# Where ScalarE rounds the weights of the third unit ahead

**Profiler page.** How to read it: one execution, slowest core, us unless ns; L and a number is a source line. 1 busy time by engine, 2 the same in 40 slices (tenths; PEclk the granted TensorE clock), 3 DMA queues, 4 the chain that set the end, 5 groups by cost and what they waited for, 6 DMA issues and landing times. The chain is left out here.

```text
span 309.0 us, 5530 instructions; the slowest of 8 cores (305.6 to 309.0 us)
## 1 busy us (share of the span) xinstructions
PE 288.0 (93%) x2274; PEld 273.8 (89%) x2274; DVE 226.7 (73%) x280; ACT 171.4 (55%) x257; POOL 77.4 (25%) x67
## 2 busy tenths in 40 slices
PE   0889978899999999999989989999999999899996
PEld 0669967698989898989879989999999999899995
DVE  0276099999897988896769765968787787697631
ACT  1203332765667386947658666757575757665500
POOL 1100000000000000003730036777778685300000
PEclk9988899899999999999998999999999999999999
DMA  6999761974757756566674738494959596789100
GB/s 132 263 319 311 264 256 41 347 219 164 243 216 248 235 199 215 194 212 222 249 274 140 269 136 290 188 333 176 338 189 332 206 325 216 274 258 348 30 12 19
DMA packets 12690, 68.75 MB, mean 223 GB/s; under 512 B 1892, under 2 KB 3704, under 8 KB 4728
## 3 DMA queue, kind: packets, MB, share of 16 engines
q1 hardware_dynamic: 12664, 68.39, 64.4%
HBM read 67.49 MB, written 0.90 MB: 221 GB/s over the span
## 5 line engine op out<-in xcount | busy, mean ns | idle before, releaser
L728 DVE TENSOR_TENSOR w_parts<-raw,w_parts 128x2048 fp32r<-128x2048 f32 x57 | 134.9, 2372 | 0.0
L573 ACT ACTIVATE w_parts<-raw 128x2048 fp32r<-128x2048 f32 x57 | 108.9, 1912 | 11.2 <-PE banks L370 6.5
L368 PE MATMUL banks<-x_parts,w_parts 128*128 128x288 f32 x352 | 87.5, 343 | 1.0 <-DVE whole L767 0.9
L368 PE MATMUL banks<-xn_parts,w_parts 128*128 128x292 f32 x320 | 82.0, 347 | 1.0 <-DVE q_raw L780 0.9
L370 PE MATMUL banks<-x_parts,w_parts 128*128 128x144 f32 x352 | 80.9, 230 | 0.0
L370 PE MATMUL banks<-xn_parts,w_parts 128*128 128x146 f32 x320 | 74.0, 231 | 0.0
L368 PEld LDWEIGHTS banks<-x_parts,w_parts 128*128 128x128 f32 x352 | 66.3, 188 | 1.5 <-issue 1.2
L370 PEld LDWEIGHTS banks<-x_parts,w_parts 128*128 128x128 f32 x352 | 67.5, 192 | 0.0
L368 PEld LDWEIGHTS banks<-xn_parts,w_parts 128*128 128x128 f32 x320 | 60.8, 190 | 4.2 <-issue 3.6
L370 PEld LDWEIGHTS banks<-xn_parts,w_parts 128*128 128x128 f32 x320 | 61.9, 193 | 0.1
L368 PE MATMUL banks<-hid_parts,w_parts 128*128 128x288 f32 x176 | 43.1, 340 | 1.2 <-DVE hid_parts L855 1.2
(11 more groups left out here) (126 smaller groups left out, 275.8 us busy)
## 6 DMA issues: line engine op xcount, KB each, us to landing
raw<-in_w SPq DMA_DIRECT2D x62, 1024.0 KB, 6.4
x<-in_x SPq DMA_DIRECT2D x4, 274.0 KB, 7.8
raw<-in_w SPq DMA_DIRECT2D x4, 256.0 KB, 9.4
out_y<-y SPq DMA_DIRECT2D x8, 72.0 KB, 2.1
keys_s<-in_cache_k SPq DMA_DIRECT2D x1, 128.0 KB
cache_v<-in_cache_v SPq DMA_DIRECT2D x1, 128.0 KB
out_k_own<-keys SPq DMA_DIRECT2D x1, 128.0 KB, 7.2
out_v_own<-v SPq DMA_DIRECT2D x1, 128.0 KB, 5.2
```

Of the source, the lines that this page charges most:

```text
L368: pe.matmul(out[:, 0:2 * width], block_of(n, i, 0), parts[:, k, :, :].rearrange("p e c -> p (e c)"), start=first, stop=last, skip_group_ch ...
L573: act.activation(w_parts[:, m % SLOTS, 0, :], raw[:, n % RAW, :], ACT.Copy).then_inc(w_hi, 1)
L728: dve.tensor_tensor(w_parts[:, m % SLOTS, 1, :], raw[:, n % RAW, :], w_parts[:, m % SLOTS, 0, :].bitcast(F32), ALU.subtract).then_inc(w_lo, 1)
```

**Timings so far.**

| | before |
|---|---|
| time, median of 3 runs (lowest, highest) | 319.71 us (312.07, 322.13) |
| the profiled execution's own time | 310.73 us |
| its span on the slowest core | 309.0 us |
| TensorE busy | 288.0 us (93%) |
| VectorE busy | 226.7 us (73%) |
| ScalarE busy | 171.4 us (55%) |
| GpSimd busy | 77.4 us (25%) |
| DMA, mean over the span | 221 GB/s |

**Task.**

```python
xn = rms_norm(x, norm_mix_w)
h, gb, gc, q, k, v, g_conv, g_attn = split(xn @ w_in)
u = gc * h
cy = gb * causal_conv(u, conv_w)                        # three taps
ay = sliding_window_attention(rms_norm(q), rms_norm(k), v, sinks)
x = x + (sigmoid(g_conv) * cy + sigmoid(g_attn) * ay) @ w_out
xn = rms_norm(x, norm_ffn_w)
x = x + (silu(xn @ w_gate) * (xn @ w_up)) @ w_down
```

**Change tried.** In ScalarE's loop over all steps ahead of the down projection, the rounding of unit n+3 (`split_hi`) moves from the head of the step to behind `read(n)`. The loop of the down projection keeps its order.

```diff
             for n in range(U_DOWN):
                 if n == U_OUT:
                     merged_high(PAIRS - 1)
+                between(2 * n)
+                read(n)
                 for m in split_at(n, SLOTS - 1):
                     split_hi(m)
-                between(2 * n)
-                read(n)
                 if n == U_Q:
```

**Effect.** Slower: a run takes 5.2% more time than it did.

| | before | after |
|---|---|---|
| time, median | 315.89 us (4 runs) | 327.89 us (4 runs, 327.31 to 328.16) |
| ratio, 95% interval | | 1.0517 (1.0482 to 1.0553) |
| span, slowest core of the profiled execution | 309.0 us | 325.5 us |
| TensorE busy | 288.0 us | 292.7 us |
| VectorE, ScalarE busy | 226.7, 171.4 us | 225.8, 172.8 us |

The change made the kernel 5% slower. All ratios and ranges here leave disturbed runs out: two of the four before are such (the others took 311.29 and 312.07 us), and some experiments keep only one or two runs.

A forecast was written before the change was run, and what follows sets the result against it. TensorE was taken as the limit before, at 4.0 us a feed-forward unit, and closed loops of waits after; +7 (output projection), +8 (feed-forward) and +2 (mixing, gates) gave about +17 us on 311 to 312: 328 us, range 317 to 338.

The forecast's parts named there:

- two circles of waits: Output projection and feed-forward units: late rounding closes loops of about 7 us against 4.0 and 8.85 against 8.0.
- The output projection, forecast at +7 us: Loop of about 7 us for one unit against TensorE's 4.0; three units late by 3 us each, less lead.
- the lead: Output projection: about 2 us taken off the lateness of three units at 3 us each.
- The feed-forward units, forecast at +8 us: Loop through VectorE, GpSimd and ScalarE over two units: 8.85 us against 8.0, over some ten pairs.
- Mixing and gates, forecast at +2 us: Mixing and gate units have slack to absorb most of the loss, leaving +2 us.
- Nothing is given back: Whole kernel: roundings earn ScalarE no time, its work being the same, and TensorE did not wait on copies before.
- The strongest way to the other side: Feed-forward loop closes within 8.0 us, lead covers most of output projection's loop: about 315 us, within 2% (chance 0.08).

**Why the prediction was right, and where its sum was not.**

The main cause: ScalarE's rounding now stands behind the work that depends on VectorE's read, and VectorE's read stands behind the subtraction that needs ScalarE's rounding. That circle, and no longer TensorE, sets the pace of the output projection. One turn is 6.65 us for a unit, where units followed each other by about 3.6 us before, and the stage grew from 18.3 to 28.9 us, the largest part of the loss. With the move in these four steps alone the stage took 29.6 us and the kernel 322.37 us (one run) against 309.51 to 311.63. Cut on either side, the circle opened: the stage took 17.4 us with ScalarE rounding as soon as the unit is finished, and 22.6 us, so not all of the way back, with VectorE reading before it subtracts. The first of these begins each rounding one unit later than before, as the change does, so in this stage a shorter look-ahead alone costs nothing; what costs is that the rounding also waits for the dependent work.

The prediction was that the late rounding closes two circles of waits, one in the output projection and one in the feed-forward units. The direction, both circles and the total of 328 us came out (327.89), but that the total was met so closely is luck, as misses cancelled: predicted were 7 + 8 + 2 = 17 us, and measured, by stages, 10.6 + 4.6 + 3.8 + 2.9 - 4.8 = 17.1. The feed-forward units were to lose the most, and the output projection did.

- The output projection, forecast at +7 us: about 7 us a turn was near the measured 6.65. The term mis-sized is the lead (work that TensorE still had in hand) and the pace that the circle was set against. I took 2 us of lead off, and 4.0 us a unit as the pace; on core 0 the roundings of x2 were 3.16, 3.61 and 3.63 us apart before and 6.63, 6.63 and 6.64 after. These three gaps alone are 9.5 us, and no lead shows in them.
- The feed-forward units, forecast at +8 us: the circle over two units (rounding, subtraction, bank sum, GpSimd's multiplication, SiLU, GpSimd's product, high part, rounding) was there, with 8.46 us instead of the 8.85 forecast, and some ten pairs of units lose 4.6 us. Means of the page before were put in for GpSimd, but its durations depend on what VectorE does beside it: the multiplication took 0.90 us in the circle instead of the 1.71 put in, the product 2.00 instead of 1.17. That the circle is the stage's own is shown (87.0 us with the move in these steps alone, behind an output projection of 17.6 us). Which link would open it is not: with ScalarE rounding before the dependent work the units took 92.4 us, with VectorE reading before it subtracts 87.9 us, each with a new wait.
- Mixing and gates, forecast at +2 us: +0.4 and +3.4. The sum's term was too small: it counted on slack to absorb most of the loss. In the gates ScalarE's copy of the transposed attention weights now stands behind a rounding, and TensorE waits for it: 1.2 to 1.6 us on each core, before 0.2 to 0.3. On core 2 the granted clock then read 0.67 and 0.50 over two stretches of 2 us, where it was 1.00 before. By these rows the wait and the clock make an estimated 2.8 of the 3.4 us there.
- "Nothing is given back" failed. The start gained 4.8 us, as the queries' roots no longer stand behind a rounding that waits for a load. With the move in the steps ahead of the output projection alone, this gain and the gates' loss nearly cancel: ratio 0.9978 (0.9947 to 1.0008).
- The first two tiles of the down projection, not in the sum: +2.9 us. On the slowest core TensorE was nearly idle from 281 to 283 us (0.34 us busy), and then worked at a granted clock of 0.55 and 0.59 in the next two stretches of 2 us.

The strongest way to the other side, about 315 us, did not come: the output projection's circle closed in full, and the feed-forward circle stayed above 8.0 us, as GpSimd's product grew by as much as its multiplication shrank.

On GpSimd the Trainium skill (SBUF — State Buffer, section "Who interferes with whom") says that an operation of VectorE with two inputs in SBUF contends with a GpSimd operation that reads SBUF, and in its summary that the second one to issue blocks until the first is done. The traces agree both ways: a product that starts 1.20 us into a subtraction takes 2.00 us and ends 0.35 us after it, where one with VectorE idle takes 0.49 (with ScalarE rounding before the dependent work); and a subtraction that starts 0.20 us into GpSimd's multiplication takes 2.85 us instead of 2.29.

**What to carry to other kernels.**

In software pipelines whose engines each go through a fixed order, moving a step behind the work of its own iteration can make two engines wait for each other in turn; add up the circle, with one duration for each link, and set it against the time of one iteration on the limiting engine. Do it stage by stage, since one loop over the steps can hold stages where the move gains (the start: -4.8 us), costs nothing (mixing) and adds more than half to the stage (the output projection: +10.6 us on 18.3). And put into such a circle the durations that an operation has beside its new neighbours, not its mean.

**What was not expected of the hardware.**

TensorE's granted clock multiplied the price of a short wait. With the move in the feed-forward steps alone, waits of 1.9 and 1.8 us at the start of the down projection were followed on one core by four stretches of 2 us with the clock at 0.50 to 0.66 (0.50 is 1.2 of 2.4 GHz) and on another by none; the same two tiles took 14.80 and 11.87 us, before 10.49. Why the clock fell on the one core and not on the other these traces do not show.
